# The in-projection's cache copies, issued from ScalarE's queue instead of the sync engine's

**Profile.** The page is one execution under the profiler, slowest core; times in us unless marked ns, Lnnn a source line. Parts: engine busy times, 40 slices in busy tenths (PEclk is TensorE's granted clock), DMA queues, the critical chain, the costliest instruction groups (busy, mean ns, idle before and its releaser), DMA issues.

```text
span 2197.9 us, 36988 instructions
## 1 busy us (share of the span) xinstructions
PE 2130.2 (97%) x14900; PEld 2037.5 (93%) x14900; DVE 1266.1 (58%) x2329; ACT 299.9 (14%) x951; POOL 370.7 (17%) x414
## 2 busy tenths in 40 slices
PE   8999998898899999999999999999999999999997
PEld 6799996785699989999999999999999999999997
DVE  4544446534576478788884458788544444444543
ACT  3000006412310121111111013222000000000002
POOL 0000001123111012322221112222111111111210
PEclk9999999999999999999999999999999999999999
DMA  8999998699699989999999999999999999999995
GB/s 331 387 419 416 390 360 322 243 410 409 241 354 375 377 349 382 388 413 421 421 420 421 420 407 412 391 422 420 420 422 421 422 422 422 422 422 422 417 422 184
DMA packets 126497, 853.72 MB, mean 388 GB/s; under 512 B 14560, under 2 KB 24928, under 8 KB 39488
## 3 DMA queue, kind: packets, MB, share of 16 engines
q1 hardware_dynamic: 58416, 424.43, 47.8%
q0 software_dynamic: 54128, 354.58, 39.6%
q10 hardware_dynamic: 13856, 73.41, 8.2%
HBM read 838.39 MB, written 81.05 MB: 418 GB/s over the span
## 4 chain that ended last, share of the span: by engine, by line
PE 79%; DMA 12%; DVE 3%; issue 2%; ACT 2%; POOL 0%; SPq 0%; DVEq 0%; ACTq 0%; POOLq 0%
PE low L1575 54%; PE big L1575 24%; DMA WR<-wall 6%; DMA BIG<-expert_u,VB 2%; DMA BIG<-kaT 2%; DMA BIG<-va 1%; DMA BIG<-expert_v,VB 1%; ACT BIG L710 1%; DMA WR<-expert_v 1%; ACT BIG L722 0%; DVE BIG L1388 0%; DVE BIG L1023 0%; DVE BIG L1021 0%; POOL BIG L601 0%; POOL BIG L605 0%
## 5 line engine op out<-in xcount | busy, mean ns | idle before, releaser
L1575 PE MATMUL low<-HT,WR 128*128 128x176 f32 (+3 forms) x6040 | 896.8, 310 | 12.1 <-DVE BIG L1023 9.0
L1575 PEld LDWEIGHTS low<-HT,WR 128*128 128x128 f32 x6040 | 883.1, 191 | 16.8 <-issue 12.3
L1401 DVE SCALAR_TENSOR_TENSOR XT<-BIG,VB,XT 128x2048 f32<-128x2048 f32 x128 | 301.0, 2351 | 330.3 <-DMA BIG<-expert_v,VB 330.0
L1575 PE MATMUL big<-BIG,WR 128*128 (+4 forms) x2952 | 452.2, 308 | 2.7 <-DMA WR<-expert_v 2.1
L1575 PEld LDWEIGHTS big<-BIG,WR 128*128 128x128 f32 x2952 | 431.5, 192 | 4.7 <-issue 3.1
L1575 PE MATMUL low<-BIG,WR 128*128 (+3 forms) x2552 | 416.7, 318 | 8.8 <-DVE BIG L986 8.8
L1388 DVE SCALAR_TENSOR_TENSOR BIG<-BIG 128x2048 f32<-128x2048 f32 x144 | 329.2, 2290 | 165.0 <-DMA BIG<-expert_u,VB 163.8
L1575 PEld LDWEIGHTS low<-BIG,WR 128*128 128x128 f32 x2552 | 396.4, 191 | 11.1 <-issue 8.8
L615 POOL DMA_INDIRECT BIG<-expert_u,VB x144 | 165.0, 1146 | 677.7 <-DVE BIG L1388 581.7
L621 POOL DMA_INDIRECT BIG<-expert_v,VB x144 | 142.5, 990 | 578.4 <-DVE XT L1401 504.0
L1575 PE MATMUL big<-BIG 128*32 128x256 f32 (+6 forms) x1122 | 120.4, 364 | 8.4 <-DMA BIG<-va 3.2
(11 more groups left out here) (258 smaller groups left out, 1298.8 us busy)
## 6 DMA issues: line engine op xcount, KB each, us to landing
WR<-uT SPq DMA_DIRECT2D x128, 1024.0 KB, 10.4
WR<-wall SPq DMA_DIRECT2D x121, 1024.0 KB, 9.6
WR<-expert_v SPq DMA_DIRECT2D x66, 1024.0 KB, 9.4
WR<-expert_v ACTq DMA_DIRECT2D x62, 1024.0 KB, 9.3
BIG<-kaT POOLq DMA_DIRECT2D x64, 384.0 KB, 12.9
BIG<-va POOLq DMA_DIRECT2D x48, 512.0 KB, 13.3
bias_scratch<-BIG ACTq DMA_DIRECT2D x1, 6128.0 KB, 174.0
WR<-bias_scratch SPq DMA_DIRECT2D x4, 1024.0 KB, 17.0
```

The lines of the kernel that those rows point to most:

```text
L1401: nc.vector.scalar_tensor_tensor(out=x_tok, in0=rows_of(row), scalar=weight, in1=x_tok, op0=ALU.mult, op1=ALU.add).then_inc(s_vsum, 1)
L1575: return nc.tensor.matmul(out, lhsT, rhs, start=start, stop=stop, skip_group_check=True)
```

**Timings so far.**

| what | value |
|---|---|
| time, median of 3 | 2199.42 us (2190.78 to 2204.06) |
| profiled execution | 2199.66 us, span 2197.9 us |
| TensorE busy | 2130.2 us (97%) |
| ScalarE busy | 299.9 us (14%) |
| HBM read, written | 838.39 MB, 81.05 MB |
| sync engine's queue q1 | 424.43 MB |
| ScalarE's queue q10 | 73.41 MB |
| DMA share, 92 to 150 us | 1.03 |
| DMA share, 300 to 335 us | 1.00 |
| DMA share, 350 to 400 us | 0.65 |

**Computes.**

```python
def reference(x_prompt, x_sample, cache_a_k, cache_a_v, ..., w_in, ...):
    h = _rmsnorm(ys, ln_mix[l])
    qa, ka, va, qb, kb, vb = _project(h, w_in[l])        # h @ w_in, 2048 x 4352
    ka_seq = jnp.concatenate([cache_a_k[l], ka], axis=1) # 8 requests x 1024 old tokens x 16 heads x 64
    va_seq = jnp.concatenate([cache_a_v[l], va], axis=1)
    oa = _dilated_sample(qa, ka_seq, va_seq, rel_bias)
    ob, _ = _gathered_attention(qb, kb_seq, vb_seq, B_WIN, 1, A_HEADS, rel_bias, sinks)
    ys = ys + _merge(oa, ob, ln_a_out[l], ln_b_out[l], w_out[l])
    ys = ys + _cross_attn(...)       # 256 memory tokens
    ys = ys + _peer(...)             # 128*128 experts, top 16 of 8 heads
    ma = ka_seq.shape[1]
    aks.append(ka_seq[:, ma - min(A_WIN, ma):])
    avs.append(va_seq[:, ma - min(A_WIN, ma):])
```

**Change tried.** The loop's cache copies are issued by ScalarE, each after the same count of `s_used` that releases the chunk of its place, and after the two memory outputs. The eight copies behind the last two chunks stay with the sync engine.

```diff
@@ sync engine @@
             with sp.Fori(0, 8) as i:
                 for r in range(WR_N):
                     sp.wait_ge(s_used, i * WR_N + (C_IN + r - WR_N + 1))
                     sp.dma_start(WR[:, r * D:(r + 1) * D], d["wall"][bass.ds(i * WR_N + (C_IN + r), 1)].rearrange("o p w -> (o p) w")).then_inc(s_w[r], 16)
-                    for name in ("ka", "va") if r < 3 else ("ka",):
-                        src = d[name + "_flat"][bass.ds(i * WR_N + r, 1)].rearrange("o p w -> (o p) w")
-                        dst = d[name + "_out"][bass.ds(i * WR_N + r, 1)].rearrange("o p w -> (o p) w")
-                        sp.dma_start(dst, src).then_inc(s_copy, 16)
             for c in (C_OUT - 2, C_OUT - 1):
                 sp.wait_ge(s_used, c - WR_N + 1)
@@ ScalarE @@
             act.wait_ge(s_memev, 6)
             act.dma_start(d["mk_out"], mem_kT).then_inc(s_memout, 16)
             act.dma_start(d["mv_out"], mem_v).then_inc(s_memout, 16)
+            with act.Fori(0, 8) as i:
+                for r in range(WR_N):
+                    act.wait_ge(s_used, i * WR_N + (C_IN + r - WR_N + 1))
+                    for name in ("ka", "va") if r < 3 else ("ka",):
+                        src = d[name + "_flat"][bass.ds(i * WR_N + r, 1)].rearrange("o p w -> (o p) w")
+                        dst = d[name + "_out"][bass.ds(i * WR_N + r, 1)].rearrange("o p w -> (o p) w")
+                        act.dma_start(dst, src).then_inc(s_copy, 16)
 
             for n in range(9):
```

**Estimate beforehand.** The prediction took TensorE to set the in-projection's pace and its 9.0 us of waits for VectorE's sums as the most to gain. Closing five of six waits saves 7 us: 2199.4 - 7 = 2192 us, range 2180 to 2215.

**After the run.** Change in run time: +1.6%.

The changed kernel takes 2229.97 us (median of 4, 2228.55 to 2233.75), the kernel before 2201.02 us beside it: ratio 1.0159, 95% interval 1.0133 to 1.0184, so 29 us slower. The profiled execution took 2233.75 us with a span of 2231.9 us.

The account below looks back on a forecast made before the run.

Parts of the forecast that it names:

- the waits for the sums: In-projection, about 86 to 343 us: TensorE waits 9.0 us for VectorE's sums, in six waits, the most to be gained.
- five of six waits: In-projection: chunks landing in well under 15 us, instead of about 20, close five of TensorE's six waits for VectorE's sums.
- the 7 us to be saved: In-projection: estimated saving from closing five waits, 2199.4 - 7 = 2192 us; later stages start earlier by that much.
- the bias write would drain much sooner: ScalarE's write asked for at 55.6 us, 174 us to land, drains much sooner with the sync queue light.
- the copies would end some 10 us later and cost nothing: Copies finishing some 10 us later run into a stretch whose transfers leave room, costing about nothing.
- ScalarE would be through in time: ScalarE finishes issuing the copies before its next work at 344.7 us.
- the strongest way to slower: Copies start near 188 us, ScalarE still issues at 344.7, attention starts 35 us late: about 2234 us; slower by over 1% 0.13.
- the last of the waits: In-projection: the wait for the chunk asked for at 300 us remains, as four copies still go ahead of it.

**Why the prediction was wrong.**

The cause of the loss is how the DMA engines share two queues. While both queues held work the same number of packets moved from each, 273 and 272 in 30 us, but a data packet of these copies has 64 KB against 8 KB of a weight chunk. Packets of 4 bytes, 16 to each transfer of 1 MB, take part in this count, so a packet came to 33 KB against 7.4 KB in the mean. ScalarE began its copies at 85 us with 16 of them allowed within 25 us; while that heap stood the weights got 67 GB/s of the 138 GB/s that TensorE takes, two chunks landed after 35 and 41 us, and TensorE waited 37.1 us for the sums formed from the chunks where it had waited 9.0. After three of the waits its clock was lower for a while: the granted clock was 0.80 in the mean from 150 to 200 us, and 48 products took 8.4 to 9.8 us instead of 6.8. Waits and slow products make 34.7 us in the profiled execution, whose span grew by 34.0; the medians are 29 us apart. With nothing changed but the rows of the copies, cut to 8 KB, the waits from 105 to 316 us went and the kernel took 2204.59 us, 1.0023 times the kernel before (1.0002 to 1.0044). Cut to 16 KB, with 17 copies allowed in the same 25 us, the waits in the middle went as well, and the ratio was 1.0058.

Point by point:

- That TensorE sets the pace and the waits for the sums bound the gain at 9.0 us: right within the noise. With the loop's copies left out altogether the kernel took 2186.99 us against 2198.62, 11.6 us less by the medians and 6 to 14 us by the interval.
- That a chunk no longer behind the copies would land in well under 15 us, and five of six waits close: this step failed, and the outcome hangs on it. Two chunks took 35 and 41 us, and the waits grew to 37.1 us, so the 7 us to be saved became 29 us lost. The step took sharing for enough, and did not work out the share. The trace of before had the rule: from 140 to 170 us both queues moved the same number of packets (768 and 769), but 11.21 and 1.18 MB. By it, copies that come to 32 KB a packet in the mean leave the weights with their 8 KB a fifth of some 370 GB/s, 74 by this estimate, under the 138 that they need; 67 were measured. In the kernel before, the chunks' 8 KB packets and the copies' 64 KB packets started in alternating stretches of the one queue, in the order of asking; that order was what the change gave up.
- That the bias write would drain much sooner: right, 42.1 us instead of 174.0. That the copies would end some 10 us later and cost nothing looked at their end alone. Behind the bias write and the memory outputs they also began at 85.2 us instead of 47.7, and in a heap; the harm came at the start.
- That ScalarE would be through in time: right, its last copy was asked for at 318 us and its next work waited for TensorE until 378 us. So the strongest way to slower, in which ScalarE still asks for copies when its next work is due, came near the time with its 2234 us by luck, as the loss took another road. The road itself exists: with 8 KB rows that only half of the engines moved, ScalarE was still asking for copies at 470 us, TensorE waited 130 us for it, and the kernel took 2325.25 us.
- That the last of the waits stays, for the chunk that four of the remaining copies precede in its queue: right, 1.80 us.

The heap matters as well as the packets: from 190 to 300 us, with 64 KB packets still but copies asked for no faster than they land, TensorE did not wait. Releasing each copy four chunks later did not help, though: early waits fell from 35.3 to 19.0 us, the copies piled up in front of the last chunk instead, a wait of 22.3 us, and the kernel took 2244.97 us. What moving the last eight copies would do to that last wait was not tried.

The Trainium skill, DMA: Bandwidth & Descriptors, section "Queues, rings and completion order", says that each DMA engine goes round the queues that hold work for it and takes one packet at a time. The trace agrees: 273 and 272 packets in 30 us, those of 4 bytes counted.

**What to carry to other kernels.**

A queue is also an order: the copies that stood between the weight chunks in one queue took their turn there (9.0 us of waits), and moved to another queue they competed by packet size, not by turn of asking (37.1 us). Before moving bulk copies out of a queue, compare the packets and bytes of both queues in a stretch where both hold work, and set the critical stream's share against what its consumer takes. If bulk must have its own queue, cut its rows to the size of the critical stream's, over all engines, and see that it does not start with a heap. Here even that only came level: 1.0023 was the best ratio of any second queue tried.

**What the runs showed of the hardware.**

- How a DRAM-to-DRAM copy is cut decides how many engines move it: with 8 in the outer dimension the 8 KB rows went at 214 GB/s with a DMA share of 0.51 when little else ran; with 16 the engines were full and moved 396 GB/s, weights included, from 140 to 170 us. The Trainium skill, DMA: Bandwidth & Descriptors, section "Why a DMA increments its semaphore by 16 and not by 1", has the number of engines as the largest up to 16 that divides the slowest dimension (above size 1) of both source and destination. The trace agrees: half of the engines for 8.
- An engine can stand still in issuing a transfer; that the queue is full then is inferred. The issue of `mk_out` behind the bias write took 11.24 us, that of a copy mostly 0.53 us and up to 19.7 us with the slow 8 KB rows. Its later work waits as long: TensorE stood 130 us for it in that run.
- TensorE's clock fell behind waits: after waits of 13.1 and 14.7 us the next 48 products took 8.8 and 9.8 us instead of 6.8. Short waits went either way: behind 2.7 us the products took 6.8 us, behind 2.2 us, with the copies released four chunks later, 8.5 us. With no products at all, from 400 to 450 us with the 8 KB rows that half of the engines moved, the granted clock was 0.50, the lower of its two levels (1.2 against 2.4 GHz). So a wait for weights can cost more than its own length, here 6.6 us on top of 32.6.
